# Reordering the projection, the gating and the coefficient stage of the second block of a two-block model

## The diff under test

In the projection of the second block, item 3 waits for item 0's work on its bank in place of item 2's, the copies of the value rows into VZ are done pair by pair as they come, and two steps of VectorE change places. Around the first layer norm of the second block, the casts of the last w_o tiles and of the keys come before it, and those of the next tiles between the casts of the normed rows. The one-hots start at body 15 in place of 16, so 60 experts are gated at once and 68 parked, and the last u body has no gates. The first v tiles and coefficients are prepared inside that body. Parked blocks are fetched and gated at other places of the v stage, and the saved rows come back at its start, into a buffer of their own (HY). Left out of the diff here: new addresses of buffers, NK // 8 renamed to HOT_AT, NK // 2 to KEPT, the bounds of the loops on TensorE, H to HY in the last layer norm and the stores, CL as four tensors, and the multiplication of H by the final gain spread over more steps.

```diff
@@ -51,6 +51,9 @@
 PH, NK, TOPK = 8, 128, 16
 LISTS = 2 * PH
 IJG_AT = NK // 8 - 2
+HOT_AT = NK // 8 - 1
+HOT_END = HOT_AT + S // 16
+KEPT = 4 * HOT_AT
 
 
 
...
@@ -655,6 +659,15 @@
                 act.wait_ge(sem("sh_ready"), K_AT + c + 1)
                 A(kk2[:, c, :], SH[:, K_AT + c, :], ACT.Square, scale=col("k_k", c)).then_inc(sem("kksq_ready"), 1)
 
+            def value_rows(q):
+
+                act.wait_ge(sem("sh_ready"), V_AT + q + 1)
+                for h2 in range(2):
+                    rows = slice(64 * h2, 64 * h2 + 64)
+                    last = nc.scalar.copy(VZ[rows, q, :, 1 - h2, :],
+                                          SH[rows, V_AT + q, :].rearrange("p (c t) -> p c t", t=CH_T))
+                last.then_inc(sem("vz_ready"), 1)
+
             for m in range(RW_CHUNKS):
                 times_mu(m)
                 if m == 1:
...
@@ -689,11 +701,10 @@
                 if m == 12:
                     act.wait_ge(sem("keys_ready"), 2)
                     A(four(2), cum[:, :, :], ACT.Exp, scale=-DECAY).then_inc(sem("growth_ready"), 1)
-            act.wait_ge(sem("sh_ready"), RW_CHUNKS)
-            for h2 in range(2):
-                rows = slice(64 * h2, 64 * h2 + 64)
-                last = nc.scalar.copy(part(VZ[rows], 1 - h2), chunked(SH[rows, V_AT:V_AT + 4, :]))
-            last.then_inc(sem("vz_ready"), 1)
+                if m >= 12:
+                    value_rows(m - 12)
+            for q in range(2, NPAIR):
+                value_rows(q)
 
             def by_token(n):
 
@@ -819,29 +830,30 @@
             evac_high(T_MERGED, None, range(4))
             feed(FIRST["w_o"] + 1)
             evac_high(T_MERGED, None, range(4, KC))
-            feed(FIRST["w_o"] + 4)
+            feed(FIRST["w_o"] + 6)
 
             def layer_norm(k, ms_val):
 
                 root_table()
                 for t in range(NT):
                     if k == 0 and t:
-                        feed(FIRST["w_o"] + 6)
-                        tile_high(0)
                         feed(FIRST["w_o"] + 7)
+                        tile_high(0, range(4))
                     c = 2 * k + t
                     act.wait_ge(sem("mean_ready"), c + 1)
-                    A(LNS[:, t, :], H[:, t, :], ACT.Square, bias=ST[:, 88 + c:89 + c],
+                    A(LNS[:, t, :], (HY if k else H)[:, t, :], ACT.Square, bias=ST[:, 88 + c:89 + c],
                       accum_out=ST[:, 92 + c:93 + c]).then_inc(sem("var_ready"), 1)
                     root(ST[:, 96 + c:97 + c], ST[:, 96 + c:97 + c], ms_val + t)
                 if k == 0:
+                    tile_high(1, range(2))
+                    feed(FIRST["keys"])
+                    tile_high(1, range(2, 4))
                     feed(FIRST["keys"] + 1)
-                    tile_high(1)
-
-            def tile_high(t):
+
+            def tile_high(t, pairs):
 
                 tokens = slice(t * P, (t + 1) * P)
-                for b in range(4):
+                for b in pairs:
                     act.wait_ge(sem("tr_ready"), 4 * (T_X2 + t) + b + 1)
                     nc.scalar.copy(XH[:, 2 * b:2 * b + 2, tokens], tile_pair(t, b)).then_inc(
                         sem("xh_ready"), 1)
...
@@ -940,21 +952,13 @@
             nc.scalar.copy(IT[:, :], PS[:, 2, 0:S])
             nc.scalar.copy(JT[:, :], PS[:, 2, S:2 * S])
             nc.scalar.copy(GH[:, :], PS[:, 3, 0:S]).then_inc(sem("ijgT_ready"), 1)
-            with act.Fori(IJG_AT, NK // 8) as i:
+            with act.Fori(IJG_AT, HOT_AT) as i:
                 u_body(i)
 
-            u_body(NK // 8, parks=0)
-            with act.Fori(NK // 8 + 1, NK // 4) as i:
+            u_body(HOT_AT, parks=0)
+            with act.Fori(HOT_AT + 1, HOT_END) as i:
                 u_body(i, parks=1)
             rest_high(S // 16 - 1, 3)
-            park(S // 16 - 1, 1)
-            feed_at[0] = FIRST["v_table"] + RING
-
-            act.wait_ge(sem("x2_stored"), 16)
-            act.wait_ge(w_used, FIRST["v_table"])
-            act.dma_start(LG2[:, :], rows_in[4:5, :].broadcast_to([P, D])).then_inc(sem("ln_landed"), 16)
-            act.dma_start(LB2[:, :], rows_in[5:6, :].broadcast_to([P, D])).then_inc(sem("ln_landed"), 16)
-
 
             V0 = FIRST["v_table"]
 
@@ -964,33 +968,63 @@
                 nc.scalar.copy(CH[:, slot, :], HS[:, j, :] if isinstance(j, int) else HS[:, bass.ds(j, 1), :].rearrange(
                     "p a s -> p (a s)")).then_inc(sem("ch_ready"), 1)
 
+            last_u = NK // 4 - 1
+            assert HOT_END == last_u
+            split_high_dyn(U0, 4 * last_u + RING, 0)
+            split_high_dyn(U0, 4 * last_u + RING + 1, 1)
+            u_evac(last_u, 0)
+            park(S // 16 - 1, 1)
+            act.wait_ge(sem("gated"), S // 4)
+            split_high_dyn(U0, 4 * last_u + RING + 2, 2)
+            for slot in range(2):
+                c_high(slot, slot, True)
+            u_evac(last_u, 1)
+            split_high_dyn(U0, 4 * last_u + RING + 3, 3)
+            for slot in range(2, 4):
+                c_high(slot, slot, True)
+            feed_at[0] = V0 + RING
+
             def fetch(block_, b):
 
                 src = rest_dram[block_] if isinstance(block_, int) else \
                     rest_dram[bass.ds(block_, 1)].rearrange("a p n -> p (a n)")
                 act.dma_start(stage[:, b, :, :].rearrange("p j a -> p (j a)"), src).then_inc(sem(f"fetched{b}"), 16)
 
-            act.wait_ge(sem("gated"), S // 4)
-            for c in range(RING):
-                c_high(c, c, True)
             for b in range(2):
                 act.wait_ge(sem(f"parked{b}"), 16 * (S // 16))
-            for b in range(2):
                 fetch(b, b)
-            with act.Fori(0, NK // 8 - 1) as i:
+            act.wait_ge(sem("x2_stored"), 16)
+            act.wait_ge(w_used, V0)
+            act.dma_start(LG2[:, :], rows_in[4:5, :].broadcast_to([P, D])).then_inc(sem("ln_landed"), 16)
+            act.dma_start(LB2[:, :], rows_in[5:6, :].broadcast_to([P, D])).then_inc(sem("ln_landed"), 16)
+            act.dma_start(HY[:, :, :].rearrange("p t d -> p (t d)"), x2_dram).then_inc(sem("x2_back"), 16)
+
+            def next_blocks(i):
+
+                for c in range(2):
+                    act.wait_ge(sem("rest_gated"), 2 * i + (c + 1))
+                    fetch(2 * i + (c + 2), c)
+
+            def coefficients(j, c):
+
+                split_high_dyn(V0, j, c)
+                c_high(j, c)
+
+            for j in range(RING, 3 * RING):
+                coefficients(j, j % RING)
+                if j in (6, 8, 10):
+                    next_blocks(j // 2 - 3)
+            with act.Fori(2, HOT_AT - 1) as i:
                 for c in range(4):
-                    split_high_dyn(V0, 4 * i + RING + c, c)
-                    c_high(4 * i + RING + c, c)
-                    if c % 2:
-                        act.wait_ge(sem("rest_gated"), 2 * i + (c // 2 + 1))
-                        fetch(2 * i + (c // 2 + 2), c // 2)
+                    coefficients(4 * i + RING + c, c)
+                    if c == 0:
+                        next_blocks(i + 1)
             for c in range(4):
-                split_high_dyn(V0, NK // 2 + c, c)
-            act.wait_ge(sem("rest_gated"), S // 8)
-            act.dma_start(H[:, :, :].rearrange("p t d -> p (t d)"), x2_dram).then_inc(sem("x2_back"), 16)
-            for c in range(4):
-                c_high(NK // 2 + c, c)
-            with act.Fori(NK // 8, NK // 4 - 1) as i:
+                split_high_dyn(V0, KEPT + c, c)
+                if c == 0:
+                    act.wait_ge(sem("rest_gated"), S // 8)
+                c_high(KEPT + c, c)
+            with act.Fori(HOT_AT, NK // 4 - 1) as i:
                 for c in range(4):
                     split_high_dyn(V0, 4 * i + RING + c, c)
                     c_high(4 * i + RING + c, c)
@@ -1246,7 +1280,7 @@
 
             def second_item(i):
 
-                evacuated_item(2 if i == 3 else i - 3)
+                evacuated_item(i - 3)
                 item_b(FIRST["rwkv"] + i, PS[:, second_bank(i), 0:S])
 
             def decay_and_rate():
...
@@ -1623,15 +1659,18 @@
                 pe.wait_ge(w_lo, j + (V0 + 1))
                 pe.wait_ge(sem("cl_ready"), j + 1)
                 for t in tiles:
-                    h, l = CH[:, c, t * P:(t + 1) * P], CL[:, c, t * P:(t + 1) * P]
+                    h, l = CH[:, c, t * P:(t + 1) * P], CL[c][:, t * P:(t + 1) * P]
                     for half in range(2):
                         wh = WH[:, slot, half * 512:(half + 1) * 512]
                         wl = WL[:, slot, half * 512:(half + 1) * 512]
                         last = split([(h, wh), (h, wl), (l, wh)], PS[:, 2 * t + half, :], start, stop)
                 return last
 
-            for c in range(4):
-                v_item(c, c, start=(c == 0)).then_inc(w_used, 1)
+            v_item(0, 0, start=True, tiles=[1])
+            wait("u_bank_free", NK // 2)
```

(100 more changed lines are left out.)

## The computation

```python
def second_block(x, ...):
    p = x @ w_in                                   # fox | rwkv | gate columns
    rwkv_cols = _token_shift(p[..., rwkv part], mu)
    y_fox = _forgetting_attention(q, k, v, f_logit + bias)
    y_rwkv = _rwkv7_time_mix(...)                  # chunked recurrence over 64 tokens
    merged = sigmoid(gate_fox) * (y_fox @ p_fox) + sigmoid(gate_rwkv) * (y_rwkv @ p_rwkv)
    x = layer_norm(DN_ALPHA * x + merged @ w_o)
    x = layer_norm(DN_ALPHA * x + _peer(x, w_q, sub_keys, u_table, v_table))

def _peer(xb):                                     # 8 heads, 128 x 128 experts, top 16
    q = (xb @ w_q).reshape(t, 8, 2, 128)
    s = einsum('thpd,hpkd->thpk', q, sub_keys)
    # top 16 of each half, then top 16 of the 256 sums -> idx, gate = softmax(best_s)
    h = gelu(einsum('thkd,td->thk', u_table[idx], xb), approximate=False)
    return einsum('thk,thkd->td', gate * h, v_table[idx])
```

## Where the time went without the edit

| | before |
|---|---|
| time, median of 3 | 1471.98 us (1470.68 to 1478.38) |
| time of the profiled execution | 1475.9 us |
| its span | 1474.2 us |
| TensorE busy | 1415.0 us (96%) |
| VectorE busy | 898.2 us (61%) |
| ScalarE busy | 858.4 us (58%) |
| GpSimd busy | 779.4 us (53%) |
| mean granted TensorE clock | 0.983 |
| moved by DMA | 255.62 MB, 173 GB/s |

### Profiler output for the unedited kernel

One profiled execution on the slowest core, in us unless ns is written; L12 is line 12 of the kernel. 1 busy time (PEld: TensorE's weight loads), 2 busy tenths in 40 slices (PEclk: granted clock), 3 DMA queues, 4 the chain that ended last, 5 costly groups with the idle time before them and its releaser, 6 DMA issues.

```text
span 1474.2 us, 29358 instructions
## 1 busy us (share of the span) xinstructions
PE 1415.0 (96%) x9818; PEld 1260.2 (85%) x9818; DVE 898.2 (61%) x1928; ACT 858.4 (58%) x1441; POOL 779.4 (53%) x348
## 2 busy tenths in 40 slices
PE   7999999998999999979999999999998999999997
PEld 6778998887887767869999999999997888788886
DVE  3574641214457553452999719999996766565555
ACT  5475654447544555454766758888884454444543
POOL 5866988876655422777899986676750000000000
PEclk9999999999899999989999999999999999999999
DMA  4633656655333311644545555665657777666552
GB/s 175 214 123 115 200 186 189 188 166 172 124 134 115 116 59 33 210 170 158 174 165 195 169 192 172 196 191 180 197 165 257 243 240 236 223 214 197 190 194 100
DMA packets 75354, 255.62 MB, mean 173 GB/s; under 512 B 8472, under 2 KB 8856, under 8 KB 75032
## 3 DMA queue, kind: packets, MB, share of 16 engines
q1 hardware_dynamic: 64192, 231.76, 48.8%
q10 hardware_dynamic: 11096, 22.95, 4.6%
HBM read 244.20 MB, written 10.49 MB: 173 GB/s over the span
## 4 chain that ended last, share of the span: by engine, by line
PE 56%; POOL 20%; issue 14%; DVE 6%; ACT 2%; DMA 1%; POOLq 0%; ACTq 0%; DVEq 0%; SPq 0%
PE PS L1033 49%; POOL WL L396 19%; PE PS L1581 2%; PE PS L1403 1%; PE PS L1307 1%; PE PS L1360 1%; DMA RAW<-weights 0%; PE PS L1382 0%; DVE GA L1732 0%; DMA fbias<-fox_bias 0%; POOL KK L436 0%; DVE GA L1731 0%; PE PS L1363 0%; DVE BK L1935 0%; ACT WH L454 0%
## 5 line engine op out<-in xcount | busy, mean ns | idle before, releaser
L396 POOL TENSOR_TENSOR WL<-RAW,WH 128x1024 fp32r<-128x1024 f32 x306 | 756.1, 2484 | 307.5 <-ACT WH L454 227.7
L1033 PE MATMUL PS<-XH,WH 128*128 128x256 f32 x1648 | 474.7, 288 | 11.3 <-DVE SH L1915 4.6
L1033 PE MATMUL PS<-XL,WH 128*128 128x256 f32 x1648 | 469.4, 285 | 0.0
L1033 PE MATMUL PS<-XH,WL 128*128 128x256 f32 x1648 | 469.4, 285 | 0.0
L929 ACT CAST WH<-RAW 128x1024 fp32r<-128x1024 f32 x252 | 265.0, 1052 | 248.8 <-PE PS L1033 229.7
L1033 PEld LDWEIGHTS PS<-XH,WH 128*128 128x128 f32 x1648 | 319.3, 194 | 19.2 <-issue 9.9
L1033 PEld LDWEIGHTS PS<-XL,WH 128*128 128x128 f32 x1648 | 319.5, 194 | 0.3 <-issue 0.2
L1033 PEld LDWEIGHTS PS<-XH,WL 128*128 128x128 f32 x1648 | 319.2, 194 | 0.0
L454 ACT CAST WH<-RAW 128x1024 fp32r<-128x1024 f32 x184 | 191.4, 1049 | 109.7 <-PE PS L1033 88.1
L2358 DVE TENSOR_TENSOR WL<-RAW,WH 128x1024 fp32r<-128x1024 f32 x128 | 156.5, 1223 | 93.2 <-ACT WH L929 92.9
L1033 PE MATMUL PS<-WH,CH 128*128 128x512 f32 x512 | 201.2, 393 | 7.4 <-DVE CL L2337 7.4
(11 more groups left out here) (404 smaller groups left out, 1921.3 us busy)
## 6 DMA issues: line engine op xcount, KB each, us to landing
RAW<-weights SPq DMA_DIRECT2D x438, 512.0 KB, 3.5
gates_rest<-stage ACTq DMA_DIRECT2D x32, 256.0 KB, 4.5
stage<-gates_rest ACTq DMA_DIRECT2D x32, 256.0 KB, 3.5
H<-x SPq DMA_DIRECT2D x2, 512.0 KB, 4.8
LG<-rows ACTq DMA_DIRECT2D x2, 512.0 KB, 5.4
LB<-rows ACTq DMA_DIRECT2D x2, 512.0 KB, 6.3
x<-H ACTq DMA_DIRECT2D x1, 1024.0 KB, 5.6
H<-x ACTq DMA_DIRECT2D x1, 1024.0 KB, 4.8
```

What stands on the lines that cost most here:

```text
L396: nc.gpsimd.tensor_tensor(WL[:, slot, :], RAW[:, slot, :], plain(WH[:, slot, :]), ALU.subtract).then_inc(w_lo, 1)
L1033: last = mm(dst, a, b, start=start and k == 0, stop=stop and k == len(pairs) - 1)
```

## A guess before measuring

TensorE, busy 96% of 1474.2 us, was taken to bound the kernel. Gains of 7, 4.0, 5 and 1.5 us (17.5), less 1.5 us for DMA, led to a forecast of 1456 us, range 1447 to 1466 us.

## Timing with the edit

The edit saved 1.1% of the run time.

The changed kernel takes 1457.62 us (median of 4, 1454.09 to 1458.75) against 1471.97 us; the ratio is 0.9886, with a 95% interval of 0.9867 to 0.9905. In microseconds that is about 16.8, with 14 to 20 as the interval. The ratio is one of means over all executions, that of the profile of before (1475.9 us) included; the two medians are only 14.4 us apart, inside the same interval. The profiled spans are 1457.0 and 1474.2 us, 17.2 apart.

The account below looks back on a forecast made before the run.

Parts of the forecast that it names:

- Passage from u to v: From u table to v table: TensorE's 5.3 us coefficient wait and an estimated 1.7 us of low clock go, 7 us.
- the clock term: Between u and v tables: an estimated 1.7 us of low TensorE clock after its standstill is taken away.
- Middle of the v stage: Between casts in the v stage: finer spacing and early return of saved rows remove 4.0 us, 1.9 of it low clock.
- Projection: Second block's projection: shorter waits on SH (perhaps 2.5 us), VZ (1.7) and rn (half of 1.7), 5 us together.
- The first term: Second block's projection: item 3 waits for item 0's bank work; perhaps 2.5 of the 4.6 us SH wait go.
- The other two: Second block's projection: the VZ wait of 1.7 us goes, and half of the rn wait of 1.7 us.
- Layer norm: Second block's first layer norm: the 8.9 us chain through H stays; splitting casts trims the 3.7 us XL wait, 1.5 us.
- DMA at the start of the v stage: V stage start: 1 MB of saved rows returns together with gain, bias and gate loads, a cost of 1.5 us.
- The collisions of one-hots and index work: Slower case, chance 0.04: earlier one-hots collide with index work and loads delay weight tiles, new waits of 25 us, 1481 us.

Follow-up runs that it names:

- The expert part alone: Changed kernel with its projection and layer-norm changes undone, leaving the gating, v-tile preparation, fetch and saved-row changes: 1465.29 us against 1474.99, ratio 0.9941.
- the projection part alone: Kernel before with item 3's bank wait, pair-by-pair value rows and the moved rn and final-gain steps: 1469.89 us against 1474.99, ratio 0.9963.

## Looking back

### Why the prediction was right, and where its steps were not

The forecast was 1456 us within 1447 to 1466; measured were 1457.62 us. That the total came so near is partly luck: one cost of 5.2 us was not foreseen, and it was made up by a foreseen cost that did not come and by three gains that were somewhat larger than forecast. Against the medians (14.4 us apart) the forecast gain of 16 us was a little too high, against the ratio (16.8 us) a little too low; both lie within the interval of 14 to 20 us.

The main cause of the 16.8 us (ratio 0.9886) is idle time of TensorE, and the low clock after it, taken out at four places. TensorE stood still 59.2 us before and 42.4 us after: 4.3 us less in the projection, 4.3 around the first layer norm, 5.3 in the passage from the u to the v table, 2.1 in the v stage. Its busy time stayed at 1415 us only because slower products in the v stage took what less time at the low clock gave back; with their cause removed it is 1409.2 us. The expert part alone gave a ratio of 0.9941 (8.7 us), the projection part alone 0.9963 (5.5 us); what is left for the layer norm is 0.9886 / (0.9941 x 0.9963) = 0.9981, 2.7 us, a remainder with some 4 us of uncertainty to either side.

- **Passage from u to v, forecast 7 us (a wait of 5.3 us and 1.7 of low clock): right, the clock term a little small.** The 5.3 us wait for the first CL, the low half of the v coefficients, is gone, and from the transposes of the gate indices (ijg) to the first v product it takes 245.6 us in place of 251.8: the wait and 0.9 us of low clock. With the slower v products mended, the v stage was 6.0 us shorter than before, of which the middle accounts for 4.0; the other 2.0 are the low clock at its start. So the passage gave 8.2 us, 2.9 of them low clock. Which piece of the expert part did it (gating that ends one body earlier, tiles prepared under an ungated body, the opening on other banks) was not tested apart.
- **Middle of the v stage, forecast 4.0 us by finer spacing and an early return of the saved rows: closed.** From 1280 to 1300 us TensorE was busy 17.92 us with 72 matmuls, now 20.00 us with 89, and in the whole v stage it no longer stands still, where it did for 2.1 us.
- **Missing from the forecast: slower v products.** To make room, the change took the four CL buffers out of one piece and put three of them at addresses that are off a multiple of 128 bytes by 64. TensorE loads its stationary operand from them. Three products (high x high, low x high, high x low) then take 0.690 us in place of 0.680 on average, an item (one v tile, twelve products) 2.76 in place of 2.72 us, and 128 items cost 5.2 us. In the trace of the changed kernel the items with the one aligned buffer take 2.73 us, those with the three others 2.77. Moving these three buffers alone by 64 bytes brought the v stage from 353.1 to 347.9 us and the kernel to 1453.1 us (ratio 0.9849 in place of 0.9886). The offsets (3072, 4160, 5184, 6208) stand in the changed kernel, in a line left out of the diff shown, and the forecast passed over them. The Trainium skill, page "SBUF — State Buffer", section "Operand start alignment", asks of a start address only a multiple of the element size, and calls this legality and not speed; these addresses keep to it, and the trace shows what they cost all the same.
- **Projection, forecast 5 us: 5.5 us, by one of its three terms.** The forecast was 2.5 us off the 4.6 us wait for SH (the projected columns, which item 3, the fourth of the projection, waited for), 1.7 for VZ (the value rows) and 0.9 for rn (the norms of the keys). The first term was too small: with item 3 waiting for item 0's bank work in place of item 2's, and nothing else changed, the wait for SH fell from 4.6 to 0.4 us and the kernel took 1468.5 us, 5.2 us less, which within the noise of 2 us is the whole. The other two were too large: the VZ wait was to vanish and fell from 1.7 to 1.2 us; the rn wait was to halve and rose to 2.3 us. What item 3 waited for was long because two multiplications by the final gain, 3.43 us, stood ahead of the second bank's work; left there, they cost 0.4 us once item 3 no longer waited behind them.
- **Layer norm, forecast 1.5 us from the wait for XL (the low half of the rows), with the chain through H (the rows being normed) left as it is: wrong on both counts.** The XL wait of 3.7 us belongs to earlier stages, as its line number tells; the one of this stage was 0.6 us before and is 0.4 after. This is its line in the waits before:

```profile
PE PS L1033 <- DVE XL L2207: 0.6, 1, 0.6
```

  The wait for H fell from 8.9 to 4.8 us. The chain was longer than it had to be: on the second token tile, VectorE's steps took these times while GpSimd worked, in the timeline of the kernel before:

```profile
631.93 3.14 DVE L2193 SCALAR_TENSOR_TENSOR XS<-H,ST,LG 128x1024 f32<-128x1024 f32 x1
...
635.60 4.98 DVE L2199 SCALAR_TENSOR_TENSOR H<-XS,ST,LB 128x512 f32<-128x512 f32 x2
...
628.83 5.16 POOL L436 TENSOR_TENSOR KK<-RAW,KK 128x1024 fp32r<-128x1024 f32 x2 [6.43 <-ACT KK L454]
633.94 6.09 POOL L436 TENSOR_TENSOR WL<-RAW,WH 128x1024 fp32r<-128x1024 f32 x2
```

  Where GpSimd does not hold them up the same steps take 1.28 and 1.42 us. ScalarE's casts decide when GpSimd starts; cast earlier, the keys and the next tile are done before these steps. With only the order of those casts changed, the wait for H was 4.8 us and the kernel 2.1 us faster (ratio 0.9986, interval 0.9973 to 0.9999); with the keys alone it was 7.2 us and the time the same. The traces show 4.0 us for this stretch, the timings 2 to 3 with intervals that reach 4.0, so it is not shown that any of it is given back elsewhere.
- **DMA at the start of the v stage, forecast as a cost of 1.5 us: no cost seen.** The DMA share rose to 0.90 and the saved rows took 13.4 us to land, where the page of the kernel before has 4.8, but TensorE was busy 20.00 of 20 us in both stretches from 1100 to 1140 us, at the start of the v stage. The collisions of one-hots and index work that were feared did not come either: TensorE waits 1.2 us for the one-hots in place of 1.1.

```profile
H<-x ACTq DMA_DIRECT2D x1, 1024.0 KB, 4.8
```

The forecast terms were 7 + 4 + 5 + 1.5 - 1.5 = 16; measured are 8.2 for the passage with its clock, 4.0, 5.5, 2.7, 0 and -5.2 for the slower products, together 15.2 (a sum of trace readings and timings), with 16.8 as the whole and 14 to 20 as its interval. The cost that was not foreseen was offset by the DMA cost of 1.5 us that did not come, and by 1.2 us more from the layer norm, 1.2 from the low clock and 0.5 from the projection.

### What to carry to other kernels

When buffers are packed into freed space, look at the start addresses of what TensorE loads as its stationary operand, and count matmuls per busy stretch before and after: an engine that is busy 100% of the time can still be slower. A wait on the critical path is not the sum of its steps' least times: see what runs beside them, and whether an order that costs nothing moves that away. And a wait should be for what the bank or buffer really needs; here one needless wait was worth all that its part of the change brought, within 2 us.

### What the runs showed of the hardware

- **Start address of the stationary operand.** With three of the four buffers 64 bytes off a multiple of 128 bytes the mean distance from the start of a product with CL to the next start was 0.234 us, with all four aligned 0.227, and 0.228 and 0.229 against 0.227 and 0.226 for the other two, between 1300 and 1400 us. Granted clock (1.00) and the recorded length of the weight load (188 ns) are the same. Other offsets were not tried, and why the offset costs time is not shown.
- **VectorE beside GpSimd.** A step of VectorE with two inputs from SBUF does not share the time with a subtraction of GpSimd, it waits: in the trace of the changed kernel a step on 128x1 elements that else takes 0.16 us begins at 619.39 us, takes 1.40 us and ends as GpSimd ends, at 620.8. The wait goes both ways: a subtraction of GpSimd that begins at 623.70 us, while a step of VectorE with two inputs from SBUF runs until 624.3, takes 2.84 us in place of 2.39. A step with one input from PSUM (H<-H,ST,PS) was stretched in neither: it took its 0.74 us beside GpSimd at 618.6 us, and the two subtractions there took 4.75 us together. The Trainium skill, page "SBUF — State Buffer", section "SBUF: two separate sides", describes this as an exclusive lock that VectorE's instructions with two SBUF inputs and GpSimd's instructions contend for, where the one that comes second waits for the whole instruction. The trace agrees: before, a step of 1.28 us took 3.14, and the two subtractions of GpSimd behind it took 6.09 us together in place of 4.8.
- **Variation of the clock.** The same code from the start of the token shift in the projection to the first transpose of the value rows took 54.9 and 55.1 us in two executions at a granted clock of 0.97, and 57.7 us in two others at 0.91; the stretch behind it took 67.0 to 69.1 us. Differences of 2 us between two traces need a timing with several executions.
